# Layer 0's output stage: the first norm's squares are added on VectorE and summed once, and the next norm's sums are spread over the short stream's blocks

## The chip, the cores and the metric

The kernel runs on one core of a Trainium2 chip. The metric is device time in microseconds (us), the median of the runs of one kernel. Before the change it is 2806.9 us.

## The reference

Two transformer models are run one behind the other on a sequence of 512 tokens of width 1024 (`x`), with a context of 256 tokens (`ctx`) that only the first model has. The part that matters here is the end of layer 0's mixer. Its output projection is applied to both streams, and each stream's result is normed, gated and added to the stream; then the stream is normed again and goes into the feed-forward.

```
def rmsnorm(x, g):
    xf = x.astype(jnp.float32)
    y = xf * lax.rsqrt(jnp.mean(xf * xf, axis=-1, keepdims=True) + EPS)
    return (y * g.astype(jnp.float32)).astype(x.dtype)

    y = jnp.concatenate([a, b], axis=-1) @ w_out          # 512 tokens
    yc = jnp.concatenate([ac, bc], axis=-1) @ w_out       # 256 tokens
...
        x = x + gt_m * rmsnorm(y, g_post_mix[l])
        h = modulate(x, g_pre_ffn[l], sh_f, sc_f)
        x = x + gt_f * rmsnorm(swiglu(h, w_ffn_in[l], w_ffn_out[l]), g_post_ffn[l])
```

## The kernel before

Activations lie with channels on the 128 partitions: a stream is eight chunks (`KC = 8`) of 128 channels, each 512 columns (tokens) wide for the first stream (`x`, also "the long stream") and 256 for the second (`ctx`, "the short stream"). All weights come as one stream of 128x1024 blocks. SyncE loads a block (`load_block`, L308), ScalarE makes its rounded copy `w_hi` (`split_hi`, L317), GpSimd the remainder `w_lo` (`split_lo`, L323). The buffers for a block are four deep (`RING = 4`), so the split of block c+4 waits until TensorE is through with block c (`w_used`). A product is three matmuls for every chunk of 128 inputs (high by high, low by high, high by low), so a block is 24 matmuls (`product`, L346).

The stage in question has sixteen blocks, eight of `l0_out` (long stream, 512 columns) and then eight of `l0_outc` (short stream, 256 columns, same weights). Each engine has its own program, written out by hand in `l0_out_pe`, `l0_out_act`, `l0_out_dve`, and the engines wait on each other through counting semaphores only. Within an engine, instructions go in the written order.

- TensorE (`l0_out_pe`): block n of the long stream goes to PSUM bank n % 4. Block n of the short stream goes to bank 0 or 1 in turn (n < 6), then to 2 and 3. A short block n from 2 to 5 waits until VectorE has copied short block n-2 out of its bank (`OUT_COPIES`).
- VectorE (`l0_out_dve`): for each long block, some one to three modulation entries (`mod_entry`, L406: a weight row of 1024 times the conditioning vector, summed along the row), then the copy of the block from PSUM to `y1` (L1546). `copy(n)` is the same for a short block, to `yc` (L1550). Each modulation entry frees a buffer for which SyncE waits, in its own fixed order, with more weight blocks queued behind.
- A norm (`x_mix_post` of the projection's result, then `x_ffn_pre` of the new stream) is: ScalarE squares each chunk (`norm_square`, L522, into `nsq` or `tn`); TensorE multiplies the squares by a matrix of ones, so that they are summed over the partitions (`norm_sum`, L571, float32, 512 columns, eight accumulating into one bank); VectorE turns the sums (`norm_turn`, L581), ScalarE takes the root (`norm_root`, L549), VectorE inverts and turns back (`norm_inverse`, L563 and L564). For `x_mix_post`, VectorE then multiplies each chunk by gate and inverse and adds it to the stream (`norm_product`, L593 and L596). For `x_ffn_pre`, `norm_scaled` (L612), ScalarE's `norm_high` (L629) and `norm_low` (L620) make the input `h_hi`, `h_lo` of the feed-forward, which TensorE reads chunk by chunk (`project_first`).
- `mod_bias` (L466) and `vectors` (L471, L473, L475) turn the modulation entries into gate, scale and shift. Both inputs of L466 and of L471 are in SBUF.
- Four other norms already go another way (`ADDED_PASSES`): VectorE adds the eight squares chunk by chunk (`norm_added`, L533 for the first pair, L536 for the rest, running total in PSUM, the last one back into SBUF), and TensorE sums once (`norm_sum_added`, L576).

## Time and profile before

| what | us |
| --- | --- |
| median of 3 runs | 2806.9 |
| lowest, highest | 2806.77, 2814.83 |
| the profiled execution | 2809.41 |
| its span in the trace | 2807.6 |
| output stage, long stream: copy of block 0 to copy of block 7 | 281.5 to 322.7 |
| output stage, short stream, to the first matmul of the feed-forward | 325.0 to 357.9 |

Start times below are counted from the span's start. The profile has one row for an instruction or a group of like ones: start, duration, engine, line, what it writes and reads, how many, and in brackets how long the engine had been idle and what released it. A float32 sum of 512 columns shows as two rows or as "x2".

### The profile page before, as it was taken

How to read it: one execution, taken by the hardware profiler on the slowest of the kernel's cores; microseconds unless marked ns; L12 is line 12 of the kernel's file. 1: busy time of each engine (PE TensorE's matmuls, PEld its weight loads, DVE VectorE, ACT ScalarE, POOL GpSimd, SP SyncE). 2: the span in 40 equal slices, each digit the busy share in tenths (PEclk: the TensorE clock that was granted, in tenths of full speed). 3: DMA queues.
4: the chain of work that ended last, by engine and by line, in shares of the span. 5: the costliest groups of instructions: out<-in, count | busy, mean ns of one | idle time of the engine just before them, and what ended most of it. 6: DMA issues, size and time to landing. Idle time of an engine off the chain costs nothing.

```text
span 2807.6 us, 41314 instructions
## 1 busy us (share of the span) xinstructions
PE 2731.3 (97%) x15742; PEld 2356.4 (84%) x15742; DVE 1600.7 (57%) x2590; ACT 1079.3 (38%) x1817; POOL 1240.2 (44%) x646
## 2 busy tenths in 40 slices
PE   8989999999999999999999999999999999999998
PEld 6778788788999899988888888888877788888887
DVE  6788566677776678465656655555553522422223
ACT  3267342223445357532222332222464833422222
POOL 0333444444566443345545355444433344444443
PEclk8999999999999999999999999999999999999999
DMA  5323555443576422234444244443323232132221
GB/s 238 108 47 99 191 192 197 151 150 113 188 255 224 146 59 60 78 120 152 167 168 157 76 157 165 167 156 105 120 54 112 76 105 98 61 100 96 96 90 60
DMA packets 103865, 361.70 MB, mean 129 GB/s; under 512 B 12449, under 2 KB 14625, under 8 KB 102305
## 3 DMA queue, kind: packets, MB, share of 16 engines
q1 hardware_dynamic: 103714, 359.63, 38.0%
q8 instruction: 102, 1.67, 0.2%
q14 instruction: 49, 0.40, 0.0%
HBM read 338.61 MB, written 2.10 MB: 121 GB/s over the span
## 4 chain that ended last, share of the span: by engine, by line
PE 86%; DVE 8%; ACT 2%; issue 1%; POOL 1%; DMA 1%; POOLq 0%; SPq 0%; ACTq 0%; DVEq 0%
PE ps L346 72%; PE ps L2279 3%; PE ps L2267 2%; PE ps L2249 2%; PE ps L751 1%; PE ps L571 1%; DVE negm L2328 1%; PE ps L423 1%; PE ps L2472 1%; PE ps L2252 1%; PE ps L2034 1%; DVE dump L406 1%; POOL w_lo L323 1%; ACT prob L2301 0%; ACT w_hi L317 0%
## 5 line engine op out<-in xcount | busy, mean ns | idle before, releaser
L323 POOL TENSOR_TENSOR w_lo<-raw,w_hi 128x1024 fp32r<-128x1024 f32 x421 | 1076.0, 2564 | 1194.1 <-ACT w_hi L317 1162.7
L317 ACT ACTIVATE w_hi<-raw 128x1024 fp32r<-128x1024 f32 x441 | 460.6, 1057 | 1150.0 <-PE ps L346 1118.6
L346 PE MATMUL ps<-n_hi,w_hi 128*128 128x512 f32 (+1 forms) x1744 | 639.2, 366 | 10.4 <-DVE n_lo L878 9.5
L346 PE MATMUL ps<-n_lo,w_hi 128*128 128x512 f32 (+1 forms) x1744 | 627.5, 360 | 0.0
L346 PE MATMUL ps<-n_hi,w_lo 128*128 128x512 f32 (+1 forms) x1744 | 627.5, 360 | 0.0
L346 PEld LDWEIGHTS ps<-n_hi,w_hi 128*128 128x128 f32 x1744 | 328.8, 189 | 66.8 <-DVE n_lo L878 9.8
L346 PE MATMUL ps<-h_hi,w_hi 128*128 128x512 f32 (+1 forms) x1096 | 364.6, 348 | 10.0 <-DVE h_lo L620 4.3
L346 PEld LDWEIGHTS ps<-n_lo,w_hi 128*128 128x128 f32 x1744 | 329.0, 189 | 50.6 <-issue 1.9
L346 PEld LDWEIGHTS ps<-n_hi,w_lo 128*128 128x128 f32 x1744 | 328.7, 188 | 49.6
L346 PE MATMUL ps<-h_hi,w_lo 128*128 128x512 f32 (+1 forms) x1096 | 356.5, 340 | 0.0
L346 PE MATMUL ps<-h_lo,w_hi 128*128 128x512 f32 (+1 forms) x1096 | 356.4, 340 | 0.0
L346 PE MATMUL ps<-ffn_hi,w_hi 128*128 128x512 f32 (+1 forms) x928 | 333.5, 359 | 5.1 <-DVE y L1355 2.2
L346 PE MATMUL ps<-ffn_lo,w_hi 128*128 128x512 f32 (+1 forms) x928 | 332.3, 358 | 0.0
L346 PE MATMUL ps<-ffn_hi,w_lo 128*128 128x512 f32 (+1 forms) x928 | 332.2, 358 | 0.0
L1355 DVE TENSOR_TENSOR y<-y,ps 128x512 f32<-128x512 f32 x288 | 197.6, 687 | 186.9 <-PE ps L346 186.9
L1290 DVE TENSOR_TENSOR ps<-ffn_silu,ps 128x512 f32<-128x512 f32 (+1 forms) x107 | 68.3, 638 | 294.2 <-PE ps L346 272.1
L346 PEld LDWEIGHTS ps<-h_hi,w_hi 128*128 128x128 f32 x1096 | 201.6, 190 | 38.1 <-issue 10.9
L346 PEld LDWEIGHTS ps<-h_lo,w_hi 128*128 128x128 f32 x1096 | 201.1, 190 | 26.0 <-issue 2.9
L346 PEld LDWEIGHTS ps<-h_hi,w_lo 128*128 128x128 f32 x1096 | 200.6, 190 | 23.2
L346 PEld LDWEIGHTS ps<-ffn_hi,w_hi 128*128 128x128 f32 x928 | 175.3, 189 | 32.0 <-DVE y L1355 2.6
L406 DVE CUSTOM_DVE_ANT_0 dump<-mod_extra,modraw 128x1024 f32<-128x1024 f32 x93 | 198.2, 2132 | 4.3
L346 PEld LDWEIGHTS ps<-ffn_hi,w_lo 128*128 128x128 f32 x928 | 175.3, 189 | 25.6
(329 smaller groups left out, 3872.4 us busy)
## 6 DMA issues: line engine op xcount, KB each, us to landing
raw<-w_stream SPq DMA_DIRECT2D x441, 512.0 KB, 3.5
modraw<-mod_stream SPq DMA_DIRECT2D x88, 512.0 KB, 5.1
mod_extra<-mod_stream SPq DMA_DIRECT2D x88, 512.0 KB, 5.0
mod_pair<-mod_first SPq DMA_DIRECT2D x7, 1024.0 KB, 12.5
l_qs<-l_q_hi SPq DMA_DIRECT2D x32, 128.0 KB, 2.3
l_qs<-l_q_lo SPq DMA_DIRECT2D x32, 128.0 KB, 2.3
l_qs<-l_q_hi SPq DMA_DIRECT2D x16, 192.0 KB, 2.9
l_qs<-l_q_lo SPq DMA_DIRECT2D x16, 192.0 KB, 3.5
```

Of the source, the lines that this page charges most:

```text
L317: nc.scalar.activation(w_hi[:, c % RING, :], raw[:, c % RING, :], ACT.Copy).then_inc(hi_ready, 1)
L323: nc.gpsimd.tensor_tensor(w_lo[:, c % RING, :], raw[:, c % RING, :], w_hi[:, c % RING, :].bitcast(F32), ALU.subtract).then_inc(lo_ready, 1)
L346: mm = nc.tensor.matmul(out, w[a], x[b][:, off:off + n], start=first and i == 0, stop=last and i == 2)
L406: nc.vector.tensor_tensor_reduce(where, mod_slot(p), row, 1.0, 0.0, ALU.mult, ALU.add, outs[j]).then_inc(mod_ops, 1)
L423: mm = nc.tensor.matmul(ps[:, 3, 2 * k:2 * k + 2], mod_pairs[k][:, 0, j * P:(j + 1) * P], c_cols[:, j, :], start=j == 0, stop=j == KC - 1)
L571: mm = nc.tensor.matmul(ps[:, SUM_BANK[name] + i, 0:n], ones[:, :], buf, start=k == 0, stop=k == KC - 1)
L751: mm = nc.tensor.matmul(half(bank)[:, t * P + i:t * P + i + SUM_COLS], squares_[:, slot, t * P:(t + 1) * P], ones[:, 0:SUM_COLS], start=Tr ...
L1290: nc.vector.tensor_tensor(up_bank(f, m % 2), f["silu"][:, m % 2, 0:f["n"]], up_bank(f, m % 2), ALU.mult).then_inc(sem(f["tag"] + "_hid"), 1)
L1355: ins = nc.vector.tensor_tensor(acc, acc, out_bank(f, 8 * g + n), ALU.add)
L2249: mm = nc.tensor.matmul(score(a, i, col, w), a["qs"][head % 2][:, j, x[2]:x[2] + P], k[:, kc, kcol:kcol + w], start=j == 0, stop=j == 1 an ...
L2267: mm = nc.tensor.transpose(ps[:, 4 + g, (b - b0) * P:(b - b0 + 1) * P], prob[:, i % 2, b * P:(b + 1) * P], ident)
L2279: mm = nc.tensor.matmul(head_out(i), a["v"][z][:, blocks[b], a["vcol"](c, x)], a["pt"][p][:, i % 2, b * P:(b + 1) * P], start=b == 0 and j ...
```

## The change

`x_mix_post` becomes one of the norms with added squares. In the long stream's loop VectorE, after copying block n (n from 2 on), adds the squares of chunk n-1 to the running total, in PSUM bank 7; the seventh add follows after the loop. TensorE's eight sums between and after the long blocks go, and one sum is put into short block 1, behind its chunk k = 1. The eight sums of `x_ffn_pre`, which stood in short blocks 2 (two), 3 (three), 4 (two) and 5 (one), now stand at blocks 3 (one, one), 4 (one, one) and 5 (one, then three at its end). On VectorE the turn of the sums and `copy(0)` now come before `mod_bias` and `vectors`; `copy(1)` comes after the first product.

```
-ADDED_PASSES = ("c_mix_post", "c_ffn_pre", "x_ffn_post", "x_l1_pre")
+ADDED_PASSES = ("x_mix_post", "c_mix_post", "c_ffn_pre", "x_ffn_post", "x_l1_pre")
...
     def add_place(name):
+        if name == "x_mix_post":
+            return ps[:, 7, :]
...
             mm.then_inc(w_used, 1)
-            if n >= 3:
-                norm_sum(pe, "x_mix_post", n - 3)
-        norm_sum(pe, "x_mix_post", 5)
-        norm_sum(pe, "x_mix_post", 6)
-        sums = {(0, 4): ("x_mix_post", (7,)), (2, 7): ("x_ffn_pre", (0, 1)), (3, 7): ("x_ffn_pre", (2, 3, 4)),
-                (4, 7): ("x_ffn_pre", (5, 6)), (5, 3): ("x_ffn_pre", (7,))}
+        sums = {(3, 3): (0,), (3, 7): (1,), (4, 3): (2,), (4, 7): (3,), (5, 3): (4,), (5, 7): (5, 6, 7)}
...
-                name, chunks_ = sums.get((n, k), (None, ()))
-                for j in chunks_:
-                    norm_sum(pe, name, j)
+                if (n, k) == (1, 1):
+                    norm_sum_added(pe, "x_mix_post")
+                for j in sums.get((n, k), ()):
+                    norm_sum(pe, "x_ffn_pre", j)
...
             nc.vector.tensor_copy(y1[:, n, :], ps[:, n % 4, :]).then_inc(OUT_COPIES, 1)
+            if n >= 2:
+                norm_added(dve, "x_mix_post", n - 1)
...
+        norm_added(dve, "x_mix_post", KC - 1)
+        norm_turn(dve, "x_mix_post")
+        copy(0)
         mod_bias(dve, FFN_ENTRIES, 24, 40, modv_a[0], MOD0)
         vectors(dve, modv_a[0], 0, 1, 1, 3, 4, None)
-        norm_turn(dve, "x_mix_post")
         norm_inverse(dve, "x_mix_post")
-        product_of(0)
-        copy(0)
-        copy(1)
-        product_of(1)
-        product_of(2)
-        copy(2)
-        product_of(3)
-        product_of(4)
-        copy(3)
-        product_of(5)
-        product_of(6)
-        product_of(7)
+        for k in range(KC):
+            product_of(k)
+            if k in (0, 2, 4):
+                copy(1 + k // 2)
```

VectorE before, from the last modulation entry of the long stream's loop to the first product (L406 modulation entry, L1546 copy of a long block, L466 to L473 `mod_bias` and `vectors`, L581 turn, L563 and L564 inverse, L593 and L596 product, L1550 copy of a short block):

```order
L406 ISA dump,modv_l<-mod_extra,ps 128x1024
L406 ISA modv_l 128x1
L1546 COPY y_55<-ps 128x512
L466 TENSOR_TENSOR modv_l<-modv_l,loaded 128x16
L471 SCALAR_TENSOR_TENSOR vec_a<-modv_l,loaded 128x8
L473 COPY vec_b<-modv_l 128x8
L581 STREAM_TRANSPOSE nsq<-ps 128x512
L563 RECIPROCAL rms_t<-rms_t 128x16
L564 STREAM_TRANSPOSE ps<-rms_t 128x512
L593 SCALAR_TENSOR_TENSOR ps<-y_55,vec_g,ps 128x512
L596 TENSOR_TENSOR xl<-xl,ps 128x512
L1550 COPY yc<-ps 128x256 x2
```

The same place after (L1544 is the copy of a long block, L538 an add, L583 the turn, L565 and L566 the inverse):

```order
L1544 COPY y_55<-ps 128x512
L538 TENSOR_TENSOR ps<-ps,tn 128x512
L538 TENSOR_TENSOR tn<-ps,tn 128x512
L583 STREAM_TRANSPOSE nsq<-ps 128x512
L1550 COPY yc<-ps 128x256
L466 TENSOR_TENSOR modv_l<-modv_l,loaded 128x16
L471 SCALAR_TENSOR_TENSOR vec_a<-modv_l,loaded 128x8
L473 COPY vec_b<-modv_l 128x8
L565 RECIPROCAL rms_t<-rms_t 128x16
L566 STREAM_TRANSPOSE ps<-rms_t 128x512
```

Two adds stand ahead of the turn, the first short copy stands right behind it, and `mod_bias` and `vectors` have moved between the turn and the inverse.

VectorE in the loop, at long block 2, before and after (L535 is the first add; both of its inputs are in SBUF):

```order
L1546 COPY y_55<-ps 128x512
L406 ISA dump,modv_l<-mod_extra,ps 128x1024
L406 ISA modv_l 128x1
L406 ISA dump,modv_l<-modraw,ps 128x1024
L406 ISA modv_l 128x1
L1546 COPY y_55<-ps 128x512
```

```order
L1544 COPY y_55<-ps 128x512
L535 TENSOR_TENSOR ps<-nsq 128x512
L406 ISA dump,modv_l<-mod_extra,ps 128x1024
L406 ISA modv_l 128x1
L406 ISA dump,modv_l<-modraw,ps 128x1024
L406 ISA modv_l 128x1
L1544 COPY y_55<-ps 128x512
```

The add stands between a copy and the modulation entries of the next block, which it therefore holds back.

TensorE at the end of the long stream, before: the last matmul of block 7, the sums 4, 5 and 6 of `x_mix_post`, and the first matmuls of short block 0.

```order
L346 MATMUL ps<-h_hi,w_lo 128x512
L571 MATMUL ps<-nsq,ones 128x512 x2
L571 MATMUL ps<-tn,ones 128x512
L346 MATMUL ps<-h_hi,w_hi 128x256
L346 MATMUL ps<-h_lo,w_hi 128x256
```

After, the only sum of `x_mix_post` (L579), between the second and the third chunk of short block 1:

```order
L346 MATMUL ps<-h_hi,w_lo 128x256
L579 MATMUL ps<-tn,ones 128x512
L346 MATMUL ps<-h_hi,w_hi 128x256
L346 MATMUL ps<-h_lo,w_hi 128x256
```

The short blocks now follow the long ones directly, and the sum comes thirty matmuls later.

## Rows read from the trace of the kernel before

**Rows 1.** The page: busy time and share of the engines over the whole span.
```profile
PE 2731.3 (97%) x15742; PEld 2356.4 (84%) x15742; DVE 1600.7 (57%) x2590; ACT 1079.3 (38%) x1817; POOL 1240.2 (44%) x646
```

**Rows 2.** Chain that ended last, 270 to 385 us: start, duration, what.
```profile
316.35 0.86 PE ps L571 x2
...
322.70 1.72 PE ps L571 x4
...
329.37 1.06 ACT w_hi L317
330.43 0.22 ACT rms_t L549
...
333.20 0.35 DVE yc L1550
...
338.52 2.87 PE ps L346 x24
...
350.85 34.23 PE ps L346 x178
```

**Rows 3.** Timeline of VectorE, 274 to 380 us.
```profile
284.58 1.19 DVE L466 TENSOR_TENSOR modv_l<-modv_l,loaded 128x8 f32<-128x8 f32 x1
...
291.91 0.69 DVE L1546 COPY y<-ps 128x512 f32<-128x512 f32 x1 [2.24 <-PE ps L346]
...
297.35 0.69 DVE L1546 COPY y<-ps 128x512 f32<-128x512 f32 x1 [2.24 <-PE ps L346]
...
322.74 0.69 DVE L1546 COPY y<-ps 128x512 f32<-128x512 f32 x1 [4.52 <-PE ps L346]
323.34 0.17 DVE L466 TENSOR_TENSOR modv_l<-modv_l,loaded 128x16 f32<-128x16 f32 x1
...
328.24 0.72 DVE L581 STREAM_TRANSPOSE nsq<-ps 128x512 f32<-128x512 f32 x1 [4.45 <-PE ps L571]
330.67 0.25 DVE L563 RECIPROCAL rms_t<-rms_t 128x16 f32<-128x16 f32 x1 [1.72 <-ACT rms_t L549]
...
333.12 0.75 DVE L1550 COPY yc<-ps 128x256 f32<-128x256 f32 x2
...
352.65 0.71 DVE L581 STREAM_TRANSPOSE nsq<-ps 128x512 f32<-128x512 f32 x1
```

**Rows 4.** Timeline of TensorE, 320 to 370 us.
```profile
322.54 1.88 PE L571 MATMUL ps<-nsq,ones 128*128 128x512 f32 x4
...
327.18 1.02 PE L571 MATMUL ps<-tn,ones 128*128 128x512 f32 x2
...
333.69 0.35 PE L346 MATMUL ps<-h_hi,w_hi 128*128 128x256 f32 x1 [1.54 <-DVE yc L1550]
...
357.87 0.40 PE L346 MATMUL ps<-h_hi,w_hi 128*128 128x512 f32 x1
...
364.75 0.50 PE L346 MATMUL ps<-h_hi,w_hi 128*128 128x512 f32 x1
```

**Rows 5.** Timeline of ScalarE, 274 to 380 us.
```profile
322.80 1.06 ACT L317 ACTIVATE w_hi<-raw 128x1024 fp32r<-128x1024 f32 x1 [4.77 <-PE ps L346]
323.76 1.13 ACT L522 ACTIVATE tn<-y 128x512 f32<-128x512 f32 x2
```

**Rows 6.** Timeline of GpSimd, 274 to 380 us.
```profile
278.60 7.15 POOL L323 TENSOR_TENSOR w_lo<-raw,w_hi 128x1024 fp32r<-128x1024 f32 x3 [10.01 <-ACT w_hi L317]
...
293.44 2.40 POOL L323 TENSOR_TENSOR w_lo<-raw,w_hi 128x1024 fp32r<-128x1024 f32 x1 [1.47 <-ACT w_hi L317]
...
323.93 2.37 POOL L323 TENSOR_TENSOR w_lo<-raw,w_hi 128x1024 fp32r<-128x1024 f32 x1 [3.95 <-ACT w_hi L317]
```

**Rows 7.** Line L536, the adds of the four norms that already add.
```profile
L536 DVE TENSOR_TENSOR ps<-ps,tn x8: 433/699/700, 416.8 to 845.6; 128x512 f32<-128x512 f32 x6, 128x256 f32<-128x256 f32 x2
```

**Rows 8.** Timeline of SyncE's DMA queue, 262 to 380 us.
```profile
295.14 0.33 SPq L394 DMA_DIRECT2D modraw<-mod_stream  x1
295.51 0.43 SPq L308 DMA_DIRECT2D raw<-w_stream  x1
```

**Rows 9.** The page: DMA issues, KB each, median us from issue to landing.
```profile
raw<-w_stream SPq DMA_DIRECT2D x441, 512.0 KB, 3.5
```

**Rows 10.** Waits of TensorE's weight loads: us in total, times, longest; from 322 and 358 us.
```profile
PEld ps L571 <- ACT tn L522: 0.8, 1, 0.8
...
PEld ps L346 <- DVE h_lo L620: 0.5, 2, 0.3
```

## The prediction

> **What bounds the kernel now.** I read the page first: TensorE is busy for 97% of the span and VectorE for 57% [rows 1]. So what counts is what leaves TensorE's own row, and where TensorE stood idle. Next the chain that ended last, in the stretch of the output stage [rows 2]. The reader is to see that it runs through TensorE nearly everywhere, and leaves it once, from 329.3 to 333.7 us: a weight split on ScalarE, the root behind it in ScalarE's order, VectorE's inverse and first product, and the copy of short block 0, for which short block 2 had to wait. From 350.85 us the chain is back on TensorE and stays there into the feed-forward. The last view is the timelines of the engines over the stage [rows 3 to 6], since every wait has to be worked out anew from them.
>
> The sum is made in the time of the profiled execution (2809.4 us, span 2807.6 us). Its difference is then taken off the median of 2806.9 us, since all of it lies inside the span.
>
> **Four sums between the long blocks.** Without a sum, block follows block at 297.35 - 291.91 = 5.44 us; the four blocks that each had one took 322.74 - 297.35 = 25.39 us together [rows 3]. A float32 sum of 512 columns between other matmuls so costs 25.39/4 - 5.44 = 0.91 us (its own share is 0.86 us [rows 2], the rest is the change to it and back). Four of them gone: 4 x 0.91 = 3.63 us. The copy of long block 7 starts at 319.11 us, and the first matmul of the short stream at 322.54 - 3.63 = 318.91 us [rows 4].
>
> **Into the short stream.** Before, three sums, a wait of 0.8 us for ScalarE's last square but one [rows 10], block 0 with the eighth sum, block 1, and an idle 1.54 us stood before short block 2, which started at 333.69 us [rows 4]. After: block 0 lasts 24 matmuls, 2.88 us as the piece of 24 in the chain [rows 2], to 321.79 us. Six matmuls of block 1 (0.72 us), so the sum can start at 322.51 us; then the other 18. Block 2 could start at 318.91 + 2 x 2.88 + 0.91 = 325.58 us. That is 8.11 us earlier. Of this 6.3 us are the seven sums (7 x 0.91), the rest the two waits.
>
> **Are the adds in time?** An add with its running total in PSUM takes 0.70 us [rows 7]. ScalarE's split starts 0.06 us after the copy and its two last squares end 2.15 us after it [rows 3, 5], so at 321.26 us; the square before at 320.7 us. Adds six and seven thus run from 320.8 to about 322.25 us, 0.25 us ahead of the sum. The sum ends and the turn starts 1.06 us after its start (327.18 to 328.24 us before [rows 3, 4]), so at 323.57 us, to 324.29 us; `copy(0)` ends at 324.65 us, ahead of block 2. The cover is thin: a square or an add that is later by more than 0.25 us costs its excess in full.
>
> In the loop the adds push back what is queued behind them on VectorE: two modulation entries of 1.37 us in each block, then the copy. A square ends 1.6 us after the copy begins, the add 0.7 us later, the entries 2.7 us after that: 5.0 us of a period of 5.44 us. From block 3 on the copies stay on time.
>
> **The first add** is different, as both of its inputs are in SBUF. GpSimd works on a block from 293.44 to 295.84 us [rows 6], and the add becomes due at 293.9 us. The trace has the same case: a `mod_bias` of eight columns that began at 284.58 us took 1.19 us, to 285.77 us, when GpSimd's work ended at 285.75 us; the same instruction with sixteen columns took 0.17 us at 323.34 us, when GpSimd was idle until 323.93 us [rows 3, 6]. So the add ends at 296.5 instead of 294.6 us, the copy of block 3 comes some 2 us late, and by block 5 the delay is worked off. No matmul waits for that copy for 20 us. SyncE's modulation load for the second of these entries goes out at about 299.1 instead of 295.14 us, and the weight block queued behind it (short block 0) at 299.4 instead of 295.51 us [rows 8]. With 3.5 us to land [rows 9] it is there at 303 us, when ScalarE wants it at 302.8 us; its `w_lo` is needed at 318.9 us. Cost: none.
>
> The Trainium skill, SBUF — State Buffer, "Who interferes with whom", has this as a rule: a VectorE instruction with two SBUF inputs and a GpSimd instruction that reads SBUF exclude each other for the whole instruction, whoever is first, while one with a single SBUF input is free of it. By that rule, the trace agrees: 1.19 us against 0.17 us for `mod_bias`, and 0.70 us for adds with one input in PSUM.
>
> **`mod_bias` after the turn.** This is where I expect something back. ScalarE's next split starts when short block 0 is through, at 322.0 us; GpSimd starts 1.13 us after such a split and takes 2.4 us (322.80, 323.93, 2.37 [rows 5, 6]), so from 323.13 to 325.5 us. `mod_bias` is due at 324.6 us and, as in the row at 284.58 us, is held until 325.5 us. Then `vectors`, 0.35 us, so the inverse starts at 325.9 us, although the root has been ready since 324.7 us. From the start of the inverse to the end of the wait for the short copy it was 333.69 - 330.67 = 3.02 us [rows 3, 4], with one product in between as now. Short block 3, which needs `copy(1)`, so starts at 328.9 us instead of 325.58 + 2.88 = 328.45 us: 0.47 us lost. With no hold it would be 0 us; held for all of GpSimd's 2.4 us it would be 2.0 us. I take 0.47 us, by the order of the starts.
>
> **The second norm's sums.** Eight before and eight after, but in six groups instead of four: 2 x (0.91 - 0.86) = 0.09 us. Products come every 1.5 us from 327 us, their squares a little over 1 us later with a split in between, and each sum stands 0.6 us or more behind its square. The last product ends at 339.7 us and block 5 with its three sums at 344.7 us. The turn then starts at 344.8 us, 7.85 us earlier than at 352.65 us [rows 3], so the feed-forward's input is 0.3 us further ahead of TensorE than before. Of the small waits at 364.75 us [rows 4] I count 0.1 us as gained.
>
> **Sum.** -8.11 + 0.47 + 0.09 - 0.1 = -7.6 us. The feed-forward starts at 350.3 us instead of 357.87 us. From there TensorE is the chain, its weights and modulation loads keep their distance to it, and the 7.6 us stay to the end: 2806.9 - 7.6 = 2799.3 us, 0.27%. A measurement of this kernel can tell about 0.3% from no change, 8.4 us, so this falls just under that bound.
>
> **The rivals.** (1) *Everything goes.* `mod_bias` is not held, and all that TensorE lost in the stage comes back: 7 x 0.91 + 1.54 + 0.3 (of the wait for the square) + 0.5 (waits for `h_lo` at the feed-forward's start [rows 10]) = 8.7 us, 2798.2 us, just over the bound. For it speaks that `mod_bias` lags GpSimd's start by only 1.5 us of estimate; against it that the same case at 284.58 us was held.
>
> (2) *The wait comes back.* The last adds are late, or `copy(1)` is later than I put it, and TensorE stands again. If the adds with one PSUM input were held by GpSimd too (it works from 320.3 to 322.7 us), the seventh add would end at 324.1 us and the sum start 1.6 us late, and `mod_bias`, copy and product behind it. That leaves 7.6 - 1.6 = 6.0 us: 2800.9 us. The rows of the same adds (0.70 us at most among six) speak against it.
>
> (3) *Slower.* The weight load of short block 0 stands in SyncE's order behind two modulation loads which now wait for VectorE. Landing to `w_lo` takes 1.06 + 2.4 us, so it costs nothing if the block lands by 315.3 us, 15.9 us after its issue. Only from there on is TensorE late, one for one, and it must land after 323 us for the kernel to be slower than before, after 331 us to be slower by 0.3%: about 2816 us. The median landing of 3.5 us speaks against it, and that three loads at most are under way.
>
> (4) *The change does not do what it says.* The eight rows L571 of the norm would still stand in the stretch. The order of the instructions shows one; nothing speaks for this.
>
> **Chances.** Forecast (-7.0 to -8.4 us) 0.67; rival 1, or the same with a little more, 0.17; rival 2 0.13; rival 3 0.02; rival 4 0.01. The range takes in rivals 1 and 2 and some scatter of the three runs before (two within 0.13 us, one 8 us above): 2797.8 to 2802.4 us. Faster by over 0.3%: rival 1 and a part of the forecast's edge, 0.22. Slower by over 0.3%: 0.03. Within: 0.75.
>
> **What would show it.** In the profile after: copies of long blocks 5.44 us apart from block 3 or 4 on, the last at 319.1 us; one add near 294 us of over 2 us, the others 0.70 us; a single sum at 322.5 us with no wait for VectorE; `mod_bias` at 324.6 us with a duration of about 0.9 us; a wait of TensorE for `yc` of some 0.5 us before short block 3; the first 512-column matmul of the feed-forward at 350.3 us. The prediction is wrong if that matmul starts earlier than 349.2 us or later than 352 us, if a weight wait appears between long block 7 and the feed-forward, or if the time between that matmul and the span's end (2449.7 us before) changes by over 1 us.

## The result, and the profile after

| what | before | after |
| --- | --- | --- |
| median (lowest to highest), 18 runs each | 2812.35 us (2806.77 to 2815.49) | 2802.47 us (2801.53 to 2804.75) |
| ratio, 95% interval | | 0.997 (0.9964 to 0.9976) |
| profiled execution, its span | 2809.41, 2807.6 us | 2803.64, 2801.8 us |
| all comparisons together (without the single executions below): mean, median | 2811.0, 2810.5 us (97 executions, 2806.24 to 2817.99) | 2803.2, 2803.4 us (27 executions, 2801.53 to 2805.12) |

The change is a gain. The medians of the first comparison are 9.9 us apart; over all executions it is 2811.0 - 2803.2 = 7.8 us of the mean (7.1 us of the median), where 7.6 us had been forecast. The forecast time, 2799.3 us, is 3.2 us too low, and the measured median lies just above the range's end of 2802.4 us. So the difference was about right and the time was not; both parts of that sentence have to be shown.

The page after, against [rows 1]:

```profile
PE 2725.5 (97%) x15728; PEld 2353.3 (84%) x15728; DVE 1607.7 (57%) x2597; ACT 1078.9 (39%) x1817; POOL 1241.0 (44%) x646
```

TensorE has 14 records less (seven sums, two records each) and 5.8 us less of busy time, VectorE seven adds more and 7.0 us more. So the sums look like the larger part of what is won. This is only a first sign, since the busy time also holds what TensorE does at a lower clock, and that differs between executions (below).

The chain that ended last, 270 to 385 us, against [rows 2] (start, duration, what):

```profile
271.94 51.41 PE ps L346 x246
323.35 0.87 PE ps L579 x2
...
324.25 0.72 DVE nsq L583
324.97 0.31 DVE yc L1550
325.28 1.02 DVE modv_l L466
...
329.00 0.34 DVE yc L1550
...
329.48 1.66 PE ps L346 x12
...
342.57 2.58 PE ps L573 x6
345.15 40.03 PE ps L346 x199
```

Before the sum the chain is on TensorE without a break for 51 us; there are no sums between the long blocks any more, and no wait for the adds. The one way out of TensorE is now behind the sum: the turn, a short copy, `mod_bias` (L466) with a long duration, and the copy that short block 3 needs. The weight split of [rows 2], ScalarE's, is not in it.

VectorE's timeline, against [rows 3]:

```profile
287.16 0.69 DVE L1544 COPY y<-ps 128x512 f32<-128x512 f32 x1 [0.49 <-PE ps L346]
292.60 0.69 DVE L1544 COPY y<-ps 128x512 f32<-128x512 f32 x1 [2.24 <-PE ps L346]
294.54 2.48 DVE L535 TENSOR_TENSOR ps<-nsq 128x512 f32<-128x512 f32 x1 [1.25 <-ACT nsq L524]
299.44 0.69 DVE L1544 COPY y<-ps 128x512 f32<-128x512 f32 x1
...
303.48 0.69 DVE L1544 COPY y<-ps 128x512 f32<-128x512 f32 x1 [0.24 <-PE ps L346]
...
310.76 0.69 DVE L1544 COPY y<-ps 128x512 f32<-128x512 f32 x1
...
319.80 0.69 DVE L1544 COPY y<-ps 128x512 f32<-128x512 f32 x1 [1.94 <-PE ps L346]
321.47 0.70 DVE L538 TENSOR_TENSOR ps<-ps,tn 128x512 f32<-128x512 f32 x1 [0.98 <-ACT tn L524]
322.27 0.69 DVE L538 TENSOR_TENSOR tn<-ps,tn 128x512 f32<-128x512 f32 x1
324.25 0.72 DVE L583 STREAM_TRANSPOSE nsq<-ps 128x512 f32<-128x512 f32 x1 [1.29 <-PE ps L579]
324.89 0.39 DVE L1550 COPY yc<-ps 128x256 f32<-128x256 f32 x1
325.20 1.09 DVE L466 TENSOR_TENSOR modv_l<-modv_l,loaded 128x16 f32<-128x16 f32 x1
...
345.19 0.72 DVE L583 STREAM_TRANSPOSE nsq<-ps 128x512 f32<-128x512 f32 x1 [2.15 <-PE ps L573]
```

GpSimd's timeline, the blocks at the first add, at the last two adds and at `mod_bias`, against [rows 6]:

```profile
294.07 2.40 POOL L323 TENSOR_TENSOR w_lo<-raw,w_hi 128x1024 fp32r<-128x1024 f32 x1 [1.43 <-ACT w_hi L317]
...
320.99 2.41 POOL L323 TENSOR_TENSOR w_lo<-raw,w_hi 128x1024 fp32r<-128x1024 f32 x1 [3.03 <-ACT w_hi L317]
323.87 2.39 POOL L323 TENSOR_TENSOR w_lo<-raw,w_hi 128x1024 fp32r<-128x1024 f32 x1 [0.46 <-ACT w_hi L317]
```

Both VectorE instructions with two inputs in SBUF end with GpSimd's: the first add at 297.02 us (GpSimd 296.47 us, and an add needs some 0.7 us of its own), `mod_bias` at 326.29 us (GpSimd 326.26 us). The last two adds, with one input in PSUM, keep to 0.70 us although GpSimd works from 320.99 to 323.40 us.

TensorE's timeline, against [rows 4]:

```profile
323.19 1.02 PE L579 MATMUL ps<-tn,ones 128*128 128x512 f32 x2
...
329.48 0.35 PE L346 MATMUL ps<-h_hi,w_hi 128*128 128x256 f32 x1 [0.24 <-DVE yc L1550]
...
350.74 0.40 PE L346 MATMUL ps<-h_hi,w_hi 128*128 128x512 f32 x1
```

In this trace everything up to the stage is 0.69 us later than in the one of before: the copy of long block 1 starts at 287.16 us here and at 286.47 us there. I call the time from that copy to the first 512-column matmul of the feed-forward **the stage**; such differences fall out of it. It was 357.87 - 286.47 = 71.40 us and is 350.74 - 287.16 = 63.58 us: 7.82 us less. What comes behind it, to the span's end, was 2449.73 us and is 2451.06 us: 1.33 us more.

### The profile page after: what moved, and what is told of

Read it like the earlier page. It is cut to its first block, busy times and chain, and to the rows that moved or that the text cites. A ratio compares the mean times of both kernels' runs of the same rounds, so it can differ in the third digit from the quotient of the medians.

```text
span 2801.8 us, 41300 instructions
## 1 busy us (share of the span) xinstructions
PE 2725.5 (97%) x15728; PEld 2353.3 (84%) x15728; DVE 1607.7 (57%) x2597; ACT 1078.9 (39%) x1817; POOL 1241.0 (44%) x646
## 4 chain that ended last, share of the span: by engine, by line
PE 86%; DVE 8%; ACT 2%; issue 1%; POOL 1%; DMA 1%; POOLq 0%; SPq 0%; ACTq 0%; DVEq 0%
PE ps L346 73%; PE ps L2273 3%; PE ps L2261 2%; PE ps L2243 2%; PE ps L753 1%; DVE negm L2322 1%; PE ps L423 1%; PE ps L2466 1%; PE ps L573 1%; PE ps L2246 1%; PE ps L2028 1%; DVE dump L406 1%; POOL w_lo L323 1%; ACT prob L2295 0%; ACT w_hi L317 0%
## 5 line engine op out<-in xcount | busy, mean ns | idle before, releaser
L346 PEld LDWEIGHTS ps<-n_lo,w_hi 128*128 128x128 f32 x1744 | 328.9, 189 | 51.0 <-issue 1.9
L406 DVE CUSTOM_DVE_ANT_0 dump<-mod_extra,modraw 128x1024 f32<-128x1024 f32 x93 | 197.8, 2127 | 4.3
```

Of the source, the lines that this page charges most:

```text
L346: mm = nc.tensor.matmul(out, w[a], x[b][:, off:off + n], start=first and i == 0, stop=last and i == 2)
L406: nc.vector.tensor_tensor_reduce(where, mod_slot(p), row, 1.0, 0.0, ALU.mult, ALU.add, outs[j]).then_inc(mod_ops, 1)
```

## The experiments

**Where 1.33 us went behind the stage.** Two windows of the trace after, and below them one of before (stretch, length, then the busy time of TensorE, its weight loads, VectorE, ScalarE and GpSimd, TensorE's granted clock, DMA share, GB/s):

```profile
550.00:554.30 4.30, 2.13 (x9) 1.44 (x9) 4.30 (x6) 0.00 (x0) 1.18 (x1) 1.00 0.49 140
554.30:557.70 3.40, 3.40 (x9) 2.60 (x8) 1.05 (x2) 0.00 (x0) 0.00 (x0) 0.51 0.32 131
```

```profile
550.00:575.00 25.00, 22.84 (x101) 18.62 (x100) 19.25 (x22) 6.50 (x10) 11.15 (x5) 1.00 0.29 97
```

After an idle time of TensorE the granted clock was 0.51 for 3.4 us, the level of 1.2 GHz, and half of that time, 1.7 us, is lost. The idle time stood ahead of this matmul:

```profile
553.52 0.50 PE L346 MATMUL ps<-ffn_hi,w_hi 128*128 128x512 f32 x1 [2.17 <-DVE y L1357]
```

(The expectation of `again_after` below puts this stretch at 565.5 us; it lies at 554.3 us.) In the one trace of before, the clock stayed at 2.4 GHz there, although the same idle time stood ahead of the same matmul (2.16 us). Is that the change, or does it differ between executions of one kernel? The kernels of before and after, unchanged, were run and profiled again.

> The kernel before, once more, to see what its time does from execution to execution. Stage time means here and below: from the start of the copy of long block 1 to the first 512-column matmul of the feed-forward; it was 357.87 - 286.47 = 71.4 us before and 350.74 - 287.16 = 63.6 us after. Theory: the stage repeats to 0.1 us (71.4 us), and what differs from the first trace lies in other stages, in steps that go with stretches in which TensorE's granted clock is half; the ratio to the kernel before is 1.000 with a width of 0.1%. Rival: the stage itself scatters by over 0.5 us, so that the gain of the change is not a fixed amount.

> The changed kernel once more. Theory: stage time 63.6 us within 0.1 us; the time to the kernel before 0.9972 (7.8 us of 2810), and any further difference lies in stretches at half clock elsewhere, as in the first trace after, where one of 3.4 us at 565.5 us cost 1.7 us. Rival: the change takes more than its stage shows, 0.9965 or less (9.9 us as the two medians stand apart), by a shift of later stages that repeats.

> One more look at the kernel before, to see whether its stage always takes 71.4 us. Theory: in this or another look TensorE's clock is half right after the idle time at short block 2 and the stage takes about 73 us. Rival: 71.4 us in every look.

> The kernel before, one more sample: stage time 71.4 us, start and rest within the same two ranges as in the looks before.

> The changed kernel, one more look. Theory: stage time 63.6 us; start to the copy of long block 1 between 286.4 and 290.7 us, and the rest behind the stage between 2447.6 and 2451.4 us, as in the kernel before, according to the stretches at half clock. Rival (the change shifts one of the two for good): outside of these.

> The same kernel as after_look2, one more sample: stage time 63.6 us; start and rest within the ranges given for after_look2.

`again_before`: 2809.47 us (11 executions, 0.9994, 0.9985 to 1.0003 against before). `again_after`: 2803.56 us (9 executions, 0.9976, 0.9966 to 0.9986). The other four had one execution each: 2814.75 and 2810.25 us before, 2805.27 and 2801.09 us after. The traces, cut in three (us), with the granted clock in two of the stretches that differ:

| trace | to the copy of block 1 | stage | to the span's end | clock 25 to 70 | clock 550 to 575 |
| --- | --- | --- | --- | --- | --- |
| before | 286.47 | 71.40 | 2449.73 | 0.70 | 1.00 |
| again_before | 288.01 | 71.39 | 2451.40 | 0.66 | 0.93 |
| before_look2 | 290.22 | 71.39 | 2451.39 | 0.62 | 0.93 |
| before_look3 | 287.36 | 71.39 | 2449.75 | 0.70 | 1.00 |
| after | 287.16 | 63.58 | 2451.06 | 0.70 | 0.93 |
| again_after | 290.36 | 63.59 | 2449.35 | 0.62 | 1.00 |
| after_look2 | 290.83 | 63.60 | 2449.07 | 0.62 | 0.93 |
| after_look3 | 287.82 | 63.59 | 2447.89 | 0.66 | 1.00 |

Windows of `before` and of `again_after`, the first stretch:

```profile
25.00:70.00 45.00, 40.09 (x208) 37.33 (x208) 39.74 (x62) 13.24 (x22) 5.95 (x3) 0.70 0.42 167
```

```profile
25.00:70.00 45.00, 40.10 (x187) 37.12 (x186) 36.81 (x57) 11.93 (x20) 5.63 (x2) 0.62 0.42 167
```

The stage is the same to 0.02 us in all traces of one kernel: 71.4 and 63.6 us. What differs between executions of one kernel lies ahead of it (by up to 3.8 us, 4.4 us over all eight traces) and behind it (by up to 3.2 us), and goes with how long the clock was at 1.2 GHz in a few stretches. In the two windows above, half of the work of a low stretch is lost, so 0.70 against 0.62 over 45 us is worth about (0.70 - 0.62) x 45 = 3.6 us, of the 3.9 us between the two traces (an estimate from the rows). The two pairs 2451.4 and 2449.74 us of before differ by 1.65 us, with 0.93 against 1.00 at 550 us. The window at 550 us is not the only one: `after_look2` has 0.93 there and yet only 2449.07 us behind the stage, but it has 1.00 from 1000 to 1025 us, where `after` has 0.86. So the 1.33 us are no cost of the change: the traces after run from 2447.89 to 2451.06 us, those of before from 2449.73 to 2451.40 us.

The same shows in the whole time. Each execution has a mean granted clock over its span, and in the kernel before the time follows it (it is on record for 79 of the 97 executions before and for all 27 after; means in us, number of executions in brackets):

| clock | before | after |
| --- | --- | --- |
| 0.988 | 2814.9 (17) | |
| 0.989 | 2811.2 (23) | 2803.2 (19) |
| 0.990 | 2810.1 (18) | 2803.7 (7) |
| 0.991 | 2809.1 (8) | 2801.5 (1) |
| 0.992 | 2806.8 (13) | |

At one and the same clock the change is worth 8.0 us (the level with the most executions), 6.4 us, and 7.6 us with a single execution after.

**What the stage leaves out.** The stage ends at the first 512-column matmul of the feed-forward, and the prediction counted 0.1 us for waits just behind it. They can be read from the 55th such matmul: it starts 12.54 us behind the first in the trace before (370.41 - 357.87) and 12.29 us behind it in the trace after (363.03 - 350.74), and 12.53 and 12.28 us behind it in `again_before` and `again_after`. TensorE's waits for `h_lo` [rows 10] are gone. That is 0.25 us more, so what repeats from trace to trace is 7.82 + 0.25 = 8.07 us.

**The order without the adds.** `x_mix_post` keeps its eight sums; VectorE's new order and the new places of the second norm's sums stay.

```diff
-ADDED_PASSES = ("x_mix_post", "c_mix_post", ...)
+ADDED_PASSES = ("c_mix_post", ...)
+            if n >= 3:
+                norm_sum(pe, "x_mix_post", n - 3)
...
-                if (n, k) == (1, 1):
-                    norm_sum_added(pe, "x_mix_post")
+                if (n, k) == (0, 4):
+                    norm_sum(pe, "x_mix_post", 7)
...
-            if n >= 2:
-                norm_added(dve, "x_mix_post", n - 1)
```

> Only the reordering: x_mix_post keeps its eight sums on TensorE at their old places and VectorE adds nothing, but the turn and copy(0) come ahead of mod_bias and vectors, copy(1) comes behind the first product, and the sums of x_ffn_pre stand where the change puts them. Theory (the gain has two separate parts, seven sums and the waits): short block 2 no longer waits for a copy behind the first product, 1.54 us and the 0.1 us around it; stage time 71.4 - 1.6 = 69.8 us. Rival (the waits vanish only because the sums are gone): 71.4 us.

Measured: 2809.14 us (11 executions), 0.9988 (0.9979 to 0.9997) of before. The stage in its trace is the distance of these two rows, of VectorE's and of TensorE's timeline:

```profile
290.63 0.69 DVE L1548 COPY y<-ps 128x512 f32<-128x512 f32 x1 [0.52 <-PE ps L346]
```

```profile
360.22 0.40 PE L346 MATMUL ps<-h_hi,w_hi 128*128 128x512 f32 x1
```

That is 69.59 us, 1.81 us less than before. The order is worth 1.8 us by itself. In this run `mod_bias` took 0.17 us, at 333.81 us; GpSimd's next block began only at 334.66 us. Seven sums of 0.91 us more make 8.18 us, and less the hold of `mod_bias`, which the change has and this run has not (0.46 us, below), 7.72 us, against 7.82 us measured. The two parts of the change add up to within 0.1 us.

**The adds with VectorE's old order**: `mod_bias` and `vectors` ahead of the turn, the short copies behind the first product.

```diff
-        norm_turn(dve, "x_mix_post")
-        copy(0)
         mod_bias(dve, FFN_ENTRIES, 24, 40, modv_a[0], MOD0)
         vectors(dve, modv_a[0], 0, 1, 1, 3, 4, None)
+        norm_turn(dve, "x_mix_post")
         norm_inverse(dve, "x_mix_post")
...
+        product_of(0)
+        copy(0)
+        copy(1)
+        product_of(1)
```

> The changed kernel with VectorE's order behind the long stream as it was: mod_bias, vectors, turn, inverse, first product, then copy(0) and copy(1). Theory: short block 2 could start 6.7 us after the copy of long block 7 but waits for copy(0), which comes behind the first product 8.5 us after it; TensorE loses 1.8 us against the change, stage time 65.4 us. Rival (the adds alone bring it all): 63.6 us.

Measured: 2806.22 us (9 executions), 0.9978 (0.9968 to 0.9987); the stage 66.83 us, 1.4 us longer than expected. Windows of its trace:

```profile
326.40:328.40 2.00, 0.03 (x1) 0.00 (x0) 1.93 (x5) 0.40 (x1) 0.00 (x0) 1.00 0.53 154
329.20:332.60 3.40, 3.40 (x18) 3.40 (x17) 2.23 (x4) 1.64 (x3) 2.38 (x1) 0.50 0.01 5
332.60:335.60 3.00, 3.00 (x22) 2.52 (x21) 2.44 (x4) 1.69 (x2) 1.32 (x1) 1.00 0.56 175
```

TensorE stood idle for 2.0 us, waiting for the copy of short block 0, and then worked for 3.4 us at 1.2 GHz. The low clock after it was not in what had been expected. It gives two questions: does the idle 1.54 us of before cost such a stretch too, so that the change won it back, and is it the idle time that brings it?

**The idle time filled.** In both kernels TensorE gets 256-column matmuls into an unused bank where it would wait ahead of short block 2: 12 in the kernel before, 16 in the one with the old order.

```diff
+            if n == 2:
+                for i in range(12):
+                    nc.tensor.matmul(ps[:, 4, 0:C], tiles(c)[0][0], h_hi[:, 0, S:T], start=True, stop=True)
```

> The kernel before, with TensorE's idle 1.54 us before short block 2 filled by twelve matmuls of 256 columns (1.44 us) into an unused bank; nothing else changes and no result is used. In the trace of vector_order_old TensorE idled 2.0 us at that place and its granted clock then was half for a stretch, which cost 1.5 us more than the idle time. Theory (in some executions of the kernel before, the idle time is followed by the half clock, and that is why it is slower by more than its two traces show): stage time 71.4 us in every trace, but the median is 1 to 2 us under the kernel before and the highest times (2814 us) are fewer. Rival (the idle time of 1.54 us never brings the clock down): ratio 1.000.

> vector_order_old with its 2.0 us of idle time before short block 2 filled by sixteen matmuls of 256 columns. Theory (the half clock behind the idle time cost 1.5 us there): stage time 66.8 - 1.5 = 65.3 us, what was expected of vector_order_old at first, and a median 1 to 1.5 us lower than that of vector_order_old. Rival (the low clock comes by itself at that time): 66.8 us.

Measured, `before_filled`: 2810.65 us (12 executions), 1.0002 (0.9994 to 1.0011), the stage 71.34 us. Filling won nothing, and the four traces of before with the idle time have 71.4 us: there was no low clock in the stage before, and none of the gain comes from it. `vector_old_filled`: the stage 65.29 us, 1.54 us shorter than unfilled, as expected; but its median is 2806.98 us (11 executions, 0.9984, 0.9975 to 0.9993), no better than unfilled. The traced execution of `vector_old_filled` took 2802.55 us, 4.4 us under that median, so its trace doesn't show what the others lost. In the two traces the low clock goes with the idle time. That the idle time brings it is not shown: one trace of each kernel can't tell this from chance.

**`mod_bias` and `vectors` behind the products**, where nobody waits for VectorE.

```diff
-        mod_bias(dve, FFN_ENTRIES, 24, 40, modv_a[0], MOD0)
-        vectors(dve, modv_a[0], 0, 1, 1, 3, 4, None)
         norm_inverse(dve, "x_mix_post")
         for k in range(KC):
...
+        mod_bias(dve, FFN_ENTRIES, 24, 40, modv_a[0], MOD0)
+        vectors(dve, modv_a[0], 0, 1, 1, 3, 4, None)
```

> The changed kernel with mod_bias and vectors moved behind the last product of x_mix_post. Theory (VectorE's instruction with two SBUF inputs is held while GpSimd works on a block): the instruction no longer stands between turn and inverse, the inverse starts about 1.2 us earlier, copy(1) is done before short block 2 is through, and TensorE's wait before short block 3 (0.4 us) goes: stage time 63.2 us. Rival: the wait before block 3 has another cause (the product chain itself): 63.6 us.

Measured: the stage 63.12 us, 0.46 us less than 63.58 us; 2802.39 us (6 executions), 0.997 (0.9958 to 0.9982). Rows of VectorE's timeline:

```profile
331.76 0.42 DVE L1550 COPY yc<-ps 128x256 f32<-128x256 f32 x1
...
342.97 1.17 DVE L466 TENSOR_TENSOR modv_l<-modv_l,loaded 128x16 f32<-128x16 f32 x1
```

`mod_bias` is held again, for 1.17 us, but where VectorE would be idle. Its place after the turn costs 0.46 us, where the forecast had 0.47 us. The edit takes away `mod_bias` and `vectors` there, and not the hold alone; but the hold is 1.09 - 0.17 = 0.92 us, more than what was lost, so without it the wait before short block 3 would be gone too (worked out from the rows, not run). On TensorE's own rows the loss is 0.40 us: short block 3 starts 0.52 us behind the last matmul of block 2 (328.96 us), where 0.12 us is usual. The profile prints 0.24 us of it as idle time.

**The second norm's sums in their old groups.**

```diff
-        sums = {(3, 3): (0,), (3, 7): (1,), (4, 3): (2,), (4, 7): (3,), (5, 3): (4,), (5, 7): (5, 6, 7)}
+        sums = {(2, 7): (0, 1), (3, 7): (2, 3, 4), (4, 7): (5, 6), (5, 3): (7,)}
```

> The changed kernel with the eight sums of x_ffn_pre back at their old places (two behind short block 2, three behind 3, two behind 4, one in 5). Theory: the sums of chunks 0 and 1 then stand ahead of their squares (329.7 and 331.4 us against a block that ends at 329.1 us); TensorE waits for ScalarE there for over 1.5 us in all, of which the wait before block 3 is taken off: stage time 64.6 us, 1.0 us more than the change. Rival (only the number of sums counts, not their place): 63.6 us.

Measured: the stage 64.74 us, 1.16 us more; 2803.79 us (11 executions), 0.9979 (0.997 to 0.9988). The chain leaves TensorE for a square:

```profile
330.87 0.64 ACT nsq L524
331.51 0.04 issue
331.55 1.13 PE ps L573 x2
```

TensorE comes to short block 2 some 8 us earlier, but VectorE's first product only 4.9 us earlier (331.72 us before, 327.52 - 0.69 = 326.83 us after), so the squares of the second norm come too late for the old places. The new ones belong to the change, and are no gain by themselves.

**The single sum six matmuls earlier**, right behind short block 0.

```diff
-                if (n, k) == (1, 1):
+                if (n, k) == (0, 7):
                     norm_sum_added(pe, "x_mix_post")
```

> The changed kernel with the single sum at the end of short block 0 (behind its chunk 7) instead of behind the second chunk of block 1, 0.72 us earlier. It tests the thin cover. Theory: the seventh add ends 0.23 us ahead of the sum in the changed kernel, so now TensorE stands 0.5 us for it; the turn comes only 0.15 us earlier, block 3 starts 0.25 us later than in the changed kernel and no longer waits for copy(1): stage time 63.85 us. Rival (the adds are not what the sum waits for): 63.6 us or less.

Measured: the stage 63.77 us, 2803.0 us in one execution. TensorE's row shows the wait for the add:

```profile
323.01 1.13 PE L579 MATMUL ps<-tn,ones 128*128 128x512 f32 x2 [0.39 <-DVE tn L538]
```

So the adds are through about 0.2 us ahead of the sum's place in the change, as had been worked out.

**The first add a block later**, so that GpSimd is idle.

```diff
-            if n >= 2:
+            if n == 3:
+                norm_added(dve, "x_mix_post", 1)
+            if n >= 3:
                 norm_added(dve, "x_mix_post", n - 1)
```

> The changed kernel with the first add (both inputs in SBUF) moved from long block 2 to long block 3, where it is due before GpSimd starts on its block. Theory: it takes 0.7 us instead of 2.5 us, the copies of long blocks 3 to 6 are on time, the weight block of short block 0 is asked for about 3.5 us earlier and ScalarE no longer waits 2.7 us for it; all of that was covered, so the stage time stays 63.6 us. Rival (the held add costs TensorE something downstream): under 63.3 us.

Measured: the stage 63.60 us; 2803.24 us (5 executions), 0.9965 (0.9952 to 0.9979). The same add on VectorE's timeline:

```profile
298.57 0.69 DVE L535 TENSOR_TENSOR ps<-nsq 128x512 f32<-128x512 f32 x1
```

0.69 us instead of 2.48 us, and the stage is no shorter: what the hold costs is covered in full.

**Fewer sums in the second norm too.** Its last four squares are added in pairs on VectorE, so that TensorE sums six times instead of eight; `mod_bias` and `vectors` go behind the second norm's turn.

```diff
+    def pair_added(dve, k):
+        dve.wait_ge(n_sq, 8 * before("x_ffn_pre") + k + 1)
+        a, b = (norm_buffer("x_ffn_pre", j)[0] for j in (k - 1, k))
+        nc.vector.tensor_tensor(b, a, b, ALU.add).then_inc(pair_done, 1)
...
-        sums = {..., (4, 7): (3,), (5, 3): (4,), (5, 7): (5, 6, 7)}
+        sums = {..., (4, 7): (3,), (5, 7): (5, 7)}
```

> A version that should beat both: the changed kernel with mod_bias and vectors behind the second turn, and with the squares of x_ffn_pre's chunks 4 and 5, and 6 and 7, added on VectorE in its idle time, so that TensorE sums six times instead of eight. Theory (TensorE bounds the stage, each sum costs 0.9 us): stage time 63.1 - 1.75 = 61.4 us. Rival (the adds, both inputs in SBUF, are held by GpSimd and come late to the last sum): 62.5 us or more.

Measured: the stage 63.31 us, not the 61.4 us of my theory; 2803.35 us (5 executions), 0.9964 (0.995 to 0.9978). The adds on VectorE's timeline, and the two blocks that GpSimd works on meanwhile:

```profile
338.45 1.70 DVE L578 TENSOR_TENSOR nsq<-nsq 128x512 f32<-128x512 f32 x1
...
340.40 2.72 DVE L578 TENSOR_TENSOR tn<-tn 128x512 f32<-128x512 f32 x1
```

```profile
337.20 2.40 POOL L323 TENSOR_TENSOR w_lo<-raw,w_hi 128x1024 fp32r<-128x1024 f32 x1 [2.56 <-ACT w_hi L317]
340.22 2.35 POOL L323 TENSOR_TENSOR w_lo<-raw,w_hi 128x1024 fp32r<-128x1024 f32 x1 [0.63 <-ACT w_hi L317]
```

Both adds have two inputs in SBUF and are held, each until some 0.55 us behind the end of GpSimd's block (340.15 against 339.60 us, 343.12 against 342.57 us), so the last sum is late. The cure is not another place but another buffer: ScalarE writes squares 4 and 6 to PSUM.

```diff
     def norm_buffer(name, k):
+        if name == "x_ffn_pre" and k in (4, 6):
+            return [ps[:, 2 + k // 2, :]]
```

> two_pairs, with ScalarE writing the squares of chunks 4 and 6 to PSUM instead of SBUF, so that each of the two adds has one input in SBUF. In two_pairs they had two and took 1.70 and 2.72 us while GpSimd worked, and the stage took 63.3 us. Theory (GpSimd holds an instruction with two SBUF inputs, not one with one): both adds take 0.7 us, the last sum is not late, stage time 61.4 us. Rival (two_pairs was limited by the product chain anyway): 62.5 us or more.

Measured: the stage 61.42 us, and 2796.59 us (5 executions, 2796.34 to 2798.09), 0.995 (0.9937 to 0.9963). VectorE's and GpSimd's timelines:

```profile
338.74 0.68 DVE L580 TENSOR_TENSOR nsq<-ps,nsq 128x512 f32<-128x512 f32 x1
...
339.67 0.68 DVE L580 TENSOR_TENSOR tn<-ps,tn 128x512 f32<-128x512 f32 x1
```

```profile
337.48 2.40 POOL L323 TENSOR_TENSOR w_lo<-raw,w_hi 128x1024 fp32r<-128x1024 f32 x1 [2.57 <-ACT w_hi L317]
```

This version beats both kernels. Its first add (338.74 to 339.42 us) runs in the midst of GpSimd's block (337.48 to 339.88 us) and takes 0.68 us, where the same overlap held it for 1.70 us in `two_pairs`. The second now starts 0.21 us ahead of that block's end and is over at 340.35 us, before the next block begins (340.51 us), so the long overlap of `two_pairs` did not come up for it. Of the 6.8 us to the pooled median after (2803.4 us), 2.2 us are the stage. The other 4.6 us lie elsewhere, and go with the clock: the mean granted clock was 0.992 in all five executions, a level that none of the 27 after had. The 13 executions of before at 0.992 have a mean of 2806.8 us; the five here have 2796.8 us, 10.0 us less, and the two stages differ by 71.40 - 61.42 = 9.98 us. In its trace the part behind the stage is 2446.50 us, with windows at full clock where most others had 0.86 or 0.93:

```profile
1000.00:1025.00 25.00, 23.68 (x275) 23.60 (x274) 21.59 (x53) 17.55 (x50) 9.89 (x12) 1.00 0.24 55
```

Why five executions of this kernel in a row had it so is open; whether the version itself brings the higher clock isn't shown.

## Why the difference was right and the time was not

The prediction's steps against the trace after, with its 0.69 us taken off:

| step | forecast | measured |
| --- | --- | --- |
| copy of long block 7 | 319.11 | 319.11 |
| the sum starts, with no wait for VectorE | 322.51 | 322.50 |
| turn | 323.57 | 323.56 |
| `mod_bias`: start, duration | 324.6, 0.9 | 324.51, 1.09 |
| short block 3 starts | 328.9 | 328.79 |
| lost to `mod_bias` in its new place | 0.47 | 0.46 |
| turn of the second norm | 344.8 | 344.50 |
| feed-forward's first 512-column matmul | 350.3 | 350.05 |
| the stage against before | -7.55 | -7.82 |
| waits just behind the stage | -0.1 | -0.25 |

**The seven sums** and the waits: as forecast; `order_alone` and the change differ by 6.01 us, against 7 x 0.91 less 0.46 = 5.91 us. (7 x 0.91 is 6.4 us, not the 6.3 us that the prediction's text has; its sum of 8.11 us doesn't hang on this.) The sign "a wait of some 0.5 us before short block 3" came as 0.24 us in the profile's brackets, 0.40 us between the starts.

**The first add**: the mechanism was right, with details off. It ended at 297.02 - 0.69 = 296.33 us (forecast 296.5). The copy of block 3 came 1.40 us late (299.44 us, due 292.60 + 5.44 = 298.04), not some 2 us. That delay was worked off by block 4, whose copy started on time (303.48 us). But a second delay, which the prediction doesn't have, came at block 5: that copy was 1.84 us late, at 310.76 us where 308.92 was due, and only the one of block 7 was on time again. So the sign "5.44 us apart from block 3 or 4 on" did not come. The reason is the weight block of short block 0. SyncE issued it at 299.24 us in the time of before (forecast 299.4), but it landed 6.1 us later, not 3.5 us:

```profile
299.93 0.43 SPq L308 DMA_DIRECT2D raw<-w_stream  x1
```

```profile
306.03 1.06 ACT L317 ACTIVATE w_hi<-raw 128x1024 fp32r<-128x1024 f32 x1 [6.36 <-DMA raw<-w_stream]
```

The first row is SyncE's queue, the second ScalarE, which waited for this block and did its next square behind it; the add that needs this square and the two modulation entries behind the add then pushed back the copy of block 5. "There at 303 us" was thus wrong by 2.3 us, by the choice of the landing time: 3.5 us is the median of all 441 weight blocks [rows 9]. In this stretch it is longer even without the change. In the trace before, the same block, issued at 295.51 us, took 6.9 us, and the median of the six issued from 286 to 312 us was 7.1 us. "Cost: none" held all the same, as `first_add_late` shows: the block's `w_lo` was ready at 307.17 + 2.41 = 309.58 us, and TensorE came to it at 319.60 us, which is 10 us of cover.

**The second norm**: 0.3 us better than forecast at its turn, of which short block 3 had brought 0.1 us; it reached the feed-forward as 0.25 us. Together with the 0.25 us of the waits behind the stage, counted as 0.1 us, this makes 8.07 instead of 7.6 us. What in the small terms between short block 3 and the turn was put too high, no run singles out.

**The step that failed** is the base of the sum, and the range made from it: "its difference is then taken off the median of 2806.9 us". That was a median of three executions, two of them 0.13 us apart, and I read this nearness as a small scatter although the third was 8 us above. Over 97 executions the level is 2810.5 us (median; mean 2811.0), so the base was 3.6 us too low (4.1 us by the mean). The low pair, 2806.77 and 2806.90 us, lies where the 13 executions at a granted clock of 0.992 lie (2806.2 to 2807.6 us), the highest on record for this kernel. With the right base the forecast difference gives 2802.9 to 2803.4 us, where 2803.4 us (median; mean 2803.2) was measured over 27. Secondly, "the 7.6 us stay to the end": they do on average, but a single trace can't show it to 1 us, since the parts ahead of and behind the stage change by up to 4.4 and 3.2 us from execution to execution. The sign that I had named for this, a change by over 1 us behind the stage, did come (+1.33 us), and told nothing of the change. The range ended at 2802.4 us; with the base right, it would have ended some 4 us higher.

**The rivals.** *Everything goes* fell: `mod_bias` was held, for 1.09 us, in all four traces of the changed kernel. Its 0.5 us for the waits for `h_lo` was half right (0.25 us). *The wait comes back* fell for the adds with a PSUM input (0.70 and 0.69 us in the midst of GpSimd's work at 321 to 323 us), and *slower* fell, though the block did land late. Adds with two inputs in SBUF, in `two_pairs`, did bring a wait of its kind.

The Trainium skill, SBUF — State Buffer, "Who interferes with whom", has a VectorE instruction with two inputs in SBUF and a GpSimd instruction that reads SBUF shut each other out, while a VectorE instruction with at most one input in SBUF, outside its 2-port modes, is free of it. By that rule, the trace agrees in all five places: 2.48 and 0.69 us for the first add, 1.09 and 1.17 us for `mod_bias`, 1.70 and 2.72 against 0.68 us for the pairs.

**How large is the gain?** By the first comparison's medians it is 9.9 us (9.1 us by its means), by those of the second, `again_after` against the executions of before beside it, 6.4 us; by the pooled means 7.8 us and by the pooled medians 7.1 us; by the rows that repeat from trace to trace, 8.07 us. The level itself moves between comparisons: the means of the executions before are 2812.0, 2810.5, 2811.8 and 2810.9 us in the four, those after 2802.9 and 2804.0 us in two. So what the first comparison has above 8 us is taken for scatter. 7.8 us is 0.28% of 2811.0 us. So whether it is over 0.3% isn't settled: the interval of the ratio, 0.24 to 0.36%, has the bound within it. That the pooled mean came out 0.2 us from the forecast is in part luck, as the two comparisons by themselves give 9.9 and 6.4 us; what bears the forecast out is the table of steps above.

## What to carry to other kernels

Compare two kernels part by part, in several traces of each, before the total is believed: here the changed stage repeats to 0.02 us while the total scatters by over 11 us. Compare totals at the same mean granted clock. A forecast of the time, unlike one of the difference, needs the level from many executions, and a median of three that looks tight is no such level. A landing time is to be read from the stretch where it is needed, not from the whole kernel. Where GpSimd works beside VectorE, give a VectorE add one input in PSUM, by letting the engine that makes the input write it there; a gap in GpSimd's work is no safe place for an add with two inputs in SBUF, since it moves with every other edit. A column sum of squares on TensorE cost 0.91 us per chunk here and 0.70 us on VectorE, which had the time.

## What I had not expected of the hardware

- An idle time of TensorE of 2.0 and one of 2.17 us were each followed by 3.4 us at 1.2 GHz (329.2 us in `vector_order_old`, 554.3 us in the trace after). But the length of the idle time alone doesn't decide it: all eight traces of the two kernels have 2.13 to 2.17 us of idle time ahead of this same matmul, and the clock fell behind it in four of them (0.93 at 550 us in the table) and stayed at 2.4 GHz in the other four. `after_look3`, for one, with the same 2.17 us:

```profile
554.20 0.50 PE L346 MATMUL ps<-ffn_hi,w_hi 128*128 128x512 f32 x1 [2.17 <-DVE y L1357]
```

```profile
550.00:575.00 25.00, 22.83 (x101) 18.56 (x101) 19.27 (x23) 5.71 (x8) 11.16 (x5) 1.00 0.42 148
```

- After the 1.54 us in the stage before, the clock stayed at 2.4 GHz in all four traces. What decides in which execution a stretch falls to the low level stays open.
- One such stretch is worth some 1.7 us, and the part ahead of the stage varies by 4.4 us with its granted clock. A mean granted clock of 0.988 against 0.992 went with 2814.9 against 2806.8 us. The executions after the change spread over 3.6 us, those before over 11.7 us; none of those after had 0.988 or 0.992. With 27 against 97 of them, and in different comparisons, I can't say that the change did this.
- A 512 KB weight block took 6.1 us to land here and 6.9 us at the same place before, where the median over the kernel is 3.5 us [rows 9].
